# Two running totals for the squares of the first norm, and a later split of the first receptance item

### What does this kernel compute?

```python
def rmsnorm(x, g, eps=RMS_EPS):
    y = xf * lax.rsqrt(jnp.mean(xf * xf, axis=-1, keepdims=True) + eps)
    return y * g
def swiglu(h, w_gate, w_up, w_down):
    return (jax.nn.silu(h @ w_gate) * (h @ w_up)) @ w_down
for i in range(DEPTH):                      # DEPTH = 2
    x = x + 0.5 * swiglu(rmsnorm(x, ffn_norm[i, 0]), ...)
    x = x + mixer_i(rmsnorm(x, mix_norm[i]))    # i = 0: attention, i = 1: RWKV-7
    x = x + 0.5 * swiglu(rmsnorm(x, ffn_norm[i, 1]), ...)
# RWKV-7 begins with six mixes of h and its shifted rows, and
r, k, v = xr @ w_r, xk @ w_k, xv @ w_v      # and low-rank products (lora) xw @ w1, xa @ a1, xg @ g1
```

### What was edited?

In block 0 the squares of the four tiles `PAIR_ORDER[4:8]` go to `T1` to `T4`; VectorE adds them in three steps into `T1`, while GpSimd adds the other four into `SQACC`. TensorE multiplies both totals by ones into the same PSUM bank, four products in place of two. The other norms are as before, but the semaphores are counted up to the same values by hand. In the block with `extra` (feed-forward block 2), VectorE's split of the item behind the last down item, the first receptance item, moves from ahead of the last down item to behind its low-rank split and its `XL` tiles.

```diff
--- before.py
+++ after.py
@@ -331,11 +331,40 @@
             pool.wait_ge(sq_added, 8 * norm + 2 * u + x)
             pool.tensor_tensor(SQACC[:], SQACC[:], SQ2T[:, x, :], ALU.add).then_inc(sq_added, 1)
 
+    sq0_tile = stage_sem("attention", "sq0_tile")
+    sq0_sum = stage_sem("attention", "sq0_sum")
+    SQ0 = T1, T2, T3, T4
+
+    def first_squares_act(act):
+
+        act.wait_ge(evacuated, CREDIT)
+        for x in range(4):
+            act.activation(SQ0[x][:], X[:, PAIR_ORDER[4 + x], :], ACT.Square).then_inc(sq0_tile, 1)
+
+    def first_squares_dve(dve):
+
+        for x in (0, 2):
+            dve.wait_ge(sq0_tile, x + 2)
+            dve.tensor_tensor(SQ0[x][:], SQ0[x][:], SQ0[x + 1][:], ALU.add).then_inc(sq0_sum, 1)
+        dve.wait_ge(sq0_sum, 2)
+        dve.tensor_tensor(T1[:], T1[:], T3[:], ALU.add).then_inc(sq0_sum, 1)
+
+    def first_squares_pool(pool):
+
+        zero_squares(pool, 0)
+        for u in range(2):
+            sq_pair_pool(pool, 0, u)
+
     def norm_sums(pe, norm, s):
 
-        pe.wait_ge(sq_added, 8 * (norm + 1))
+        pe.wait_ge(sq_added, 8 * (norm + 1) if norm else 4)
+        if norm == 0:
+            pe.wait_ge(sq0_sum, 3)
         for half in range(2):
-            mm = pe.matmul(PS[:, s, 2 + half, 0:HT], ONES, SQACC[:, half * HT:(half + 1) * HT], start=True, stop=True)
+            cols = slice(half * HT, (half + 1) * HT)
+            mm = pe.matmul(PS[:, s, 2 + half, 0:HT], ONES, SQACC[:, cols], start=True, stop=norm > 0)
+            if norm == 0:
+                mm = pe.matmul(PS[:, s, 2 + half, 0:HT], ONES, T1[:, cols], start=False, stop=True)
         mm.then_inc(sum_sq, 1)
 
     def norm_root(act, norm, s):
@@ -699,6 +728,8 @@
         if x:
             plain_dve(dve, n + x - 1)
         split_item(dve, n + x + 1, cols=2 * PLAIN * P if last else ITEM)
+        if f == 0 and x == 0:
+            first_squares_dve(dve)
         if x >= 2:
             for k in (2 * x - 4, 2 * x - 3):
                 t123_dve(dve, f, k)
@@ -771,7 +802,7 @@
                     gate_own_dve(dve, d0 + 4, js + cnt)
                     for x in (S3, S2, S4):
                         gate_sum_dve(dve, d0 + 4, js + cnt, x)
-                elif d == 3 and norm is not None:
+                elif d == 3 and norm is not None and extra is None:
                     split_item(dve, d0 + 4, cols=cols)
                 if final and extra is not None and d < 3:
                     extra(dve, d)
@@ -785,6 +816,8 @@
                     dve.wait_ge(evacuated, d0 + d + 1 + CREDIT)
                     xhat_tile(None, dve, norm, d, 2 * d)
                     xhat_tile(None, dve, norm, d + 4, 2 * d + 1)
+                if final and extra is not None and d == 3:
+                    split_item(dve, d0 + 4, cols=cols)
 
     def ffn_pool(pool, f, norm=None, extra=None):
 
@@ -3133,8 +3166,10 @@
         for x in range(4, 8):
             xhat_tile(act, None, 0, PAIR_ORDER[x], x)
         round_item(act, 1)
-        for u in range(1, 4):
-            square_pair(act, 0, PAIR_ORDER[2 * u:2 * u + 2], u)
+        first_squares_act(act)
+        square_pair(act, 0, PAIR_ORDER[2:4], 1)
+        act.wait_ge(sq_added, 4)
+        act.sem_inc(sq_tile, 4)
         ffn_act(act, 0, norm=1)
         lat_act(act)
         barrier(act, 1)
@@ -3155,7 +3190,9 @@
 
     @block.gpsimd
     def _(pool):
-        residual_pool(pool, 0)
+        first_squares_pool(pool)
+        pool.wait_ge(sum_sq, 1)
+        pool.sem_inc(sq_added, 4)
         ffn_pool(pool, 0, norm=1)
         barrier(pool, 1)
         heads_pool(pool)
```

### Where does the old version spend its time?

How to read it: one execution, slowest core, us unless ns; L and a number is a source line. 1 busy time by engine, 2 the same in 40 slices (tenths; PEclk the granted TensorE clock), 3 DMA queues, 4 the chain that set the end, 5 groups by cost and what they waited for, 6 DMA issues and landing times.

```text
span 3120.5 us, 69567 instructions
## 1 busy us (share of the span) xinstructions
PE 2986.2 (96%) x29051; PEld 2870.1 (92%) x29051; DVE 2113.0 (68%) x2678; ACT 1357.8 (44%) x2411; POOL 721.9 (23%) x560
## 2 busy tenths in 40 slices
PE   7999999999999989999999999999799997899999
PEld 7999997589999989999999999999788886899999
DVE  5977865656666653878868788754446655478976
ACT  4433434455555543434443443424445553334432
POOL 1321210410000002123321133430245443212321
PEclk9999999999999999999999999999899998899999
DMA  3232322111111201232222222212000001223222
GB/s 111 97 98 81 95 65 72 35 38 35 35 51 51 64 14 68 82 95 86 90 94 82 90 90 91 95 55 99 5 10 11 17 18 40 74 76 95 87 89 85
DMA packets 78975, 208.24 MB, mean 67 GB/s; under 512 B 25505, under 2 KB 42274, under 8 KB 63714
## 3 DMA queue, kind: packets, MB, share of 16 engines
q1 hardware_dynamic: 78690, 204.16, 20.8%
HBM read 198.63 MB, written 5.49 MB: 65 GB/s over the span
## 4 chain that ended last, share of the span: by engine, by line
PE 86%; DVE 7%; ACT 4%; issue 2%; POOL 1%; DMA 0%; POOLq 0%; SPq 0%; DVEq 0%; ACTq 0%
PE PS L440 24%; PE PS L285 22%; PE PS L1553 11%; PE PS L2404 7%; PE PS L2143 5%; PE PS L613 5%; PE PS L1534 1%; PE PS L1580 1%; PE PS L2123 1%; DVE DOWN L740 1%; DVE WL L269 1%; DVE WL L406 1%; DVE X L744 1%; ACT WH L264 1%; PE PS L1199 1%
## 5 line engine op out<-in xcount | busy, mean ns | idle before, releaser
L379 POOL TENSOR_TENSOR WLF<-RAW 128x512 f32<-128x512 f32 x72 | 94.2, 1308 | 977.7 <-PE PS L285 657.0
L264 ACT ACTIVATE WH<-RAW 128x1536 fp32r<-128x1536 f32 (+3 forms) x113 | 173.2, 1533 | 325.2 <-PE PS L285 204.0
L269 DVE TENSOR_TENSOR WL<-RAW,WH 128x1536 fp32r<-128x1536 f32 (+3 forms) x113 | 219.6, 1943 | 123.1 <-ACT WH L264 123.1
L1553 PE MATMUL PS<-UKMH,CTH 128*128 128x384 f32 (+1 forms) x768 | 269.0, 350 | 0.8 <-POOL RQL L1499 0.8
L440 PE MATMUL PS<-XH,WH 128*128 128x288 f32 x864 | 254.5, 295 | 8.3 <-DVE M L481 8.3
L440 PE MATMUL PS<-XH,WL 128*128 128x288 f32 x864 | 254.7, 295 | 0.0
L1627 DVE TENSOR_REDUCE SS<-SQ 128x4 f32<-128x512 f32 x256 | 173.5, 685 | 119.2 <-ACT SQ L1612 117.3
L440 PE MATMUL PS<-XL,WH 128*128 128x288 f32 x864 | 254.2, 294 | 0.0
L1553 PE MATMUL PS<-UKMH,CTL 128*128 128x384 f32 (+1 forms) x768 | 252.4, 329 | 0.0
L1612 ACT ACTIVATE SQ<-PS 128x384 f32<-128x384 f32 (+1 forms) x384 | 172.3, 455 | 131.8 <-PE PS L1553 131.8
L285 PE MATMUL PS<-HH,WH 128*128 128x288 f32 x1056 | 225.5, 295 | 1.1 <-DVE WL L269 1.1
(11 more groups left out here) (615 smaller groups left out, 9050.7 us busy)
## 6 DMA issues: line engine op xcount, KB each, us to landing
RAW<-in_w SPq DMA_DIRECT2D x113, 1024.0 KB, 4.9
RAW<-in_w SPq DMA_DIRECT2D x48, 768.0 KB, 5.0
ROWS<-in_cache_c SPq DMA_DIRECT2D x128, 128.0 KB, 2.0
RAW<-in_w SPq DMA_DIRECT2D x16, 512.0 KB, 4.5
ROWS<-in_cache_kr SPq DMA_DIRECT2D x128, 32.0 KB, 1.8
RAW<-in_w SPq DMA_DIRECT2D x8, 384.0 KB, 3.3
X<-in_x SPq DMA_DIRECT2D x4, 576.0 KB, 7.5
out_y<-X SPq DMA_DIRECT2D x8, 288.0 KB, 2.3
```

Of the source, the lines that this page charges most:

```text
L264: act.activation(WH[n % 2][:, 0:cols], RAW[n % 2][:, 0:cols], ACT.Copy).then_inc(rounded, 1)
L269: dve.tensor_tensor(WL[n % 2][:, 0:cols], RAW[n % 2][:, 0:cols], WH[n % 2][:, 0:cols].bitcast(F32), ALU.subtract).then_inc(item_split, 1)
L1553: mm = pe.matmul(out[:, 0:c1 - c0], c[u][:, x], w, start=t == 0, stop=t == 5)
```

### How fast was the old version?

| | |
|---|---|
| median of 3 runs | 3120.05 us (3119.36 to 3124.98) |
| profiled execution | 3122.34 us, span 3120.5 us, mean granted clock 0.978 |
| TensorE busy | 2986.2 us (96%) |
| VectorE busy | 2113.0 us (68%) |
| ScalarE busy | 1357.8 us (44%) |
| GpSimd busy | 721.9 us (23%) |
| first 50 us: ScalarE square of 128 x 576 (L325) | 8, mean 672 ns |
| first 50 us: GpSimd sum of 128 x 576 (L332) | 8, mean 1824 ns |
| first 50 us: VectorE low part of 128 x 576, a subtraction (L520) | 1, 0.76 us |
| VectorE down item (L740) and sum into X (L744) | 1.34 us and 1.36 us |

### Faster or slower?

About level: a run takes 0.34% less time than it did.

| | before | changed |
|---|---|---|
| first timing, median | 3120.05 us (3115.99 to 3125.19, 7 runs) | 3111.94 us (3109.83 to 3113.79, 7 runs) |
| ratio | | 0.9966 (95% interval 0.9956 to 0.9975) |
| second timing, on another occasion | 3124.59 us (9 runs) | 3110.18 us (5 runs), ratio 0.9953 (0.9940 to 0.9967) |

The runs of before spread over 9 us in one timing alone, so a gain of this size is known only to a few us. The mean of all 42 timed runs of the kernel before in this study is 3122.8 us, that of all 12 of the changed kernel 3111.0 us: 11.8 us apart.

A forecast was written before the change was run, and what follows sets the result against it. TensorE, busy for 96% of the span, was taken to bound the kernel. About 6 us at the first block and about 6 us at the mixer's start gave 3120 - 12 = 3108; predicted 3108.5 us, range 3105 to 3114.

The forecast's parts named there:

- First wait: First block, TensorE's 4.52 us wait for the squares: both totals there before 26.6 us, so the wait goes, gaining 4.5 us.
- Price of two more products with ones: First block, TensorE: two more products with ones cost about 1 us at full clock.
- Clock behind the first wait: First block: the 5.4 us stretch at granted clock 0.50 goes, gaining about 2.7 us against full clock.
- Second wait: Mixer start behind the third feed-forward block: TensorE's 4.03 us wait for LPL falls to 0.2 to 0.5 us.
- the moved split would not hold up the mixer: Mixer start: delayed split pushes the reciprocal about 1 us; TensorE has 20 us of other products before the first mixed tile.
- Clock behind the second wait: Mixer start: the clock of 0.66 around 2025 us returns to full, gaining about 2.4 us.
- the sum: Whole kernel: about 6 us from the first block plus about 6 us from the mixer start, 3120 - 12 = 3108.
- the forecast of 12 us: Whole kernel: total gain of 12 us, about 6 us at each of the two changed places.

### Why was the prediction right in its time, and which step was off?

The forecast was 3108.5 us, from 3105 to 3114, and faster; measured were 3111.94 and 3110.18 us.

**The main cause.** TensorE sets the time, and the change takes away two of its waits: 4.52 us for the total of the squares, now none, and 4.03 us for the low part of the low-rank weights (LPL), now 0.46. That is 8.1 us of waiting, less 1.0 us for the two added products, of the 11.8 us between the means of all runs. With the squares alone changed the kernel took 3116.9 us against 3123.0, with the later split alone 3117.6 against 3123.0. Products put into both waits, so that only the clock was mended, gave 3122.0 against 3123.0, which is within the noise (0.9 us slower to 4.7 us faster): the waits themselves are the main gain, the clock the smaller part. An estimate from the traces says the same: the clock that was missing while TensorE was busy (length x (1 - clock) x busy share, over windows of 1 us) is 47.6 us in the kernel before and 44.5 and 43.5 us in the two traces of the changed one, 3 to 4 us less. The estimate is rough: with the waits filled it is 7.3 us less, and the span is only 3.8 us shorter.

**First wait: right, on a thin margin.** It was to go, as two adders would be in time. Both totals were to be there by 25 us and TensorE to want them at 26.6. GpSimd ended at 24.5 as forecast. VectorE ended at 25.9, as its two sums beside GpSimd took 1.95 us each and not the 1.2 assumed; 0.76 is one alone. The Trainium skill, in GPSIMD Engine Reference, section 8. Key points, says that GpSimd shares its SBUF interfaces with VectorE and that they contend when a VectorE instruction has two SBUF inputs. The trace agrees: these sums have two, and take 2.6 times as long beside GpSimd's. The second adder was needed: with GpSimd alone adding, and ScalarE never waiting for a buffer, TensorE still waited 3.4 us.

**Price of two more products with ones: right.** TensorE now multiplies both totals by ones. Four products took 1.96 us from 26.77 at full clock, so the two added ones cost 0.98 us against the 1 us forecast.

**Clock behind the first wait: right against one trace.** That the clock would stay full with the wait gone held: it is 1.00 behind the place. The 2.7 us for it were read from a mean granted clock of 0.50 in the 5.4 us behind the wait of the kernel before. Another trace, with the same code there, had 0.70, which is 1.6 us; with the wait filled by products the first gate item came 2.2 us earlier. The clock has two levels here, 1.2 and 2.4 GHz (products of 288 columns 0.24 or 0.13 us apart). The Trainium skill, in TensorE: Matmul & The Clock Gate, section What's actually happening, says that half rate is the state at rest and activity lifts it. The traces agree: with 34 products in the wait, the clock stayed at 1.00 behind it.

**Second wait: right.** With the split behind them, VectorE's down item, its sum and LPL were to be ready in time. A wait of 0.2 to 0.5 us was forecast, 0.46 measured, since LPL ended at 2018.4 when TensorE wanted it at 2018.0. That the moved split would not hold up the mixer also held: behind this wait TensorE has none up to the last mixed product.

**Clock behind the second wait: the step that failed.** The clock behind this wait was to return to full, for about 2.4 us. The stretch did go, but the gain from the clock was about 0.6 us. The stage from the first low-rank product to the last mixed one took 192.5 to 192.6 us in three traces with the wait and 188.2 to 188.5 in three without: about 4.2 us, of which 3.6 are wait; with the wait filled and nothing else it took 191.8, a gain of 0.7. Over 2016 to 2061 us the missing clock (length x (1 - clock), summed) is 5.1 us before, some 0.8 us of it in the wait itself, and 3.5 us after: the stretch at 2023 to 2030 is gone, but the clock now falls behind both groups of 24 narrow products (8 columns), where before it fell behind the second alone, here in the kernel before:

```profile
2051.00:2056.00 5.00, 5.00 (x37) 5.00 (x36) 4.07 (x7) 1.45 (x4) 3.54 (x6) 0.80 0.00 2
2056.00:2061.00 5.00, 5.00 (x35) 5.00 (x35) 4.93 (x8) 1.09 (x2) 2.82 (x4) 0.86 0.01 3
```

In two other traces that still have this wait it fell behind the first group alone. With 3 products in each group it fell behind neither, and the stage took 180.5 us, 8.0 us less, of which 4.7 are the products left out. So the step that failed is the term of 2.4 us for the clock: it took for granted that nothing else in the stage would lower the clock once the wait was short. Why one of two groups is spared where the wait stands was not tried.

**What lay outside the sum.** The sum took the gain of the first place to last to the end. The lead of the changed kernel's first trace says how it went: 6.1 us at the first gate item, 7.1 at the first scores product, 3.3 at the end of the heads, 2.8 at the mixer, 6.9 at its last product, 9.9 at the end. In all three traces with both parts the prompt's heads, from the first scores product to the stage behind them, take 81.1 to 81.3 us, against 77.5 in four traces without the first part: the clock is 0.66 or 0.67 in three windows of 5 us where the kernel before has 1.00, while the waits of TensorE there are the same to within 0.1 us. That takes 3.6 to 3.8 us of a lead of 7.1 to 7.8 us. With the squares alone the heads took 78.6 us, with one such fall of the clock in place of three, though that kernel arrived 9.4 us early. Why it falls there was not tried. Some 2.4 of the 9.9 us are won from the last part of the recurrence on, where the change does nothing; there the kernel before has a stretch at the lower clock at 2627 to 2633 us and the changed one has none. So the total came near the forecast of 12 us partly by luck: the two places gave 6.1 and 4.1 us, and shifts of the clock that were not in the sum took and gave about as much.

### What carries over to other kernels?

Look for TensorE's few long waits, and at what is placed ahead of the work it waits for: the split of a weight item whose first product started at 2054 us stood at 2017 us in VectorE's order, ahead of work that TensorE was waiting for, and that place cost 3.6 us. When a sum across tiles is late, first see whether its adder or its buffers bind: here the adder did, and a second total, joined by TensorE's accumulation for 1 us, took the wait away. Count a removed wait in full, but give the clock behind it a wide range: it was worth between 1.6 and 2.7 us in the first place, where 2.7 were forecast, and 0.6 us in the second, where 2.4 were. It varies between executions of the same code, and can fall again at the next group of narrow products.

### What did the runs show of the hardware beyond that?

- TensorE without a gap can lose its clock too: at 11 of 14 groups of 24 products of 8 columns, 0.112 us apart, the clock fell to 1.2 GHz; with 3 such products in a group it stayed at 2.4 GHz at both.
- Where the clock falls differs between traces in stages that the change does not touch. In the traces with both parts, which reach them 7 us earlier, the same heads took 81.1 to 81.3 us in place of 77.5. From the end of the heads to the mixer four traces took 1388.9 to 1389.4 us and four others 1392.3 to 1392.6.
- One kernel's runs spread over 9 us (3119.0 to 3128.3 in 26 runs), so that two traces alone don't tell a gain of 4 us.
